# Raw tokens as the operand of the first five weight units, with the norm weight folded into the weight tiles

## The diff under test

Units 0 to 4 (`iq` and `ik`) now multiply raw tokens `r_hi`, `r_lo`; the norm weight is multiplied into their weight tiles by GpSimd (unit 1 by VectorE), and the factor of each token, `rb`, into the sums by VectorE. The tokens are turned once: ScalarE copies the first half of each block to `x`, GpSimd adds `r_hi` and `r_lo` to make the second. The factor comes from squares of `x` chunk by chunk, added by VectorE and summed over partitions by TensorE after unit 0. While units 1 to 4 run, VectorE forms the normalised rows chunk by chunk and subtracts their upper part, and ScalarE rounds them to `h_hi`; unit 5 (`q`) is the first to use them. TensorE multiplies ones by ones (`warm`) before and between the turns. Several buffers lie elsewhere, and the DMA of the weight of the norm is now eight rows of 128, beside the row in `prm`.

```diff
 
     def w_in(kind, j, cols=P):
-        return (kind, j, [("w_in", 0, DC, W_AT[kind] + P * j, cols, "h", 0)])
+        operand = "r" if kind in ("iq", "ik") else "h"
+        return (kind, j, [("w_in", 0, DC, W_AT[kind] + P * j, cols, operand, 0)])
 
     def square(kind, j, weight, operand, chunks=DC):
         return (kind, j, [(weight, 0, chunks, P * j, P, operand, 0)])
...
 
     jobs = [("h", TT, 0), ("h", TT, 1)] + [("h", t, k) for t in range(TT) for k in range(2)]
-    jobs += [("x", t, k) for t in range(TT) for k in range(2)] + ["xs", "prm"]
+    jobs += ["prm"]
     jobs += [("iks", n) for n in range(4)] + ["lines_a", "lines_b", "selT"]
     jobs += ["ik"] + [("idx", s) for s in range(NH * (TT - 1))] + ["iwcol", "sidx"]
     jobs += [("kout", t) for t in range(TT + 1)]
...
     nbuf = hmul + [place(f"nbuf{i}", [P, T], F32, "tail", 4 * T * i) for i in range(2)]
 
-    xtok = place("xtok", [P, TT + 1, D], F32, "act_hi")
-    lines = place("lines", [NH, LW], F32, "act_hi", 22656)
+    xtok = place("xtok", [P, TT + 1, D], F32, "h_hi")
+    r_hi = place("r_hi", [P, DC, T], F32R, "qT")
+    r_lo = place("r_lo", [P, DC, T], F32R, "act_hi", 8704)
+    gain8 = place("gain8", [DC, P], F32, "tail")
+    gainT = place("gainT", [P, DC])
+    lines = place("lines", [NH, LW], F32, "vtok")
     idxp = place("idxp", [P, NB * NPG, 2, HD], F32, "act_lo")
     iks = place("iks", [P, NB, PAST], F32, "act_lo", 8192)
     prm = place("prm", [NR, D], F32, "act_lo", 17408)
     onehot = place("onehot", [NBUCK, LW], F32, "act_lo", 21504)
     relb = place("relb", [NBUCK, NH], F32, "act_lo", 24064)
-    junk = place("junk", [P, D], F32, "iqT")
-    xn = place("xn", [P, TT + 1, D], F32, "qT")
 
     relu = [place(f"relu{i}", [P, SEQ], F32, "act_lo", 17920 + 2048 * i) for i in range(2)]
     iqbd = place("iqbd", [P, NB, NS], F32, "act_hi")
...
 
-            sp.dma_start(prm[R_MIX:R_MIX + 1, :], a["norm_mix"]).then_inc(gain_in, 16)
...
                 sp.dma_start(xtok[:, t, :], a["x_prompt"][0, P * t:P * (t + 1), :]).then_inc(x_in[t], 16)
...
                     return
-                _, _, (_, _, rc, _, cc, _, _) = UNITS[n]
-                act.wait_ge(w_loaded[n % RING], 16 * (n // RING + 1 + it))
+                _, _, (_, _, rc, _, cc, operand, _) = UNITS[n]
+                if operand != "r":
+                    act.wait_ge(w_loaded[n % RING], 16 * (n // RING + 1 + it))
+                elif n == 1:
+                    act.wait_ge(w_gain_v, 1)
+                else:
+                    act.wait_ge(w_gain_p, n + 1)
                 if n >= RING:
                     act.wait_ge(w_used, n - RING + 1 + 4 * it)
                 sc.copy(whi[:, n % RING, 0:rc, 0:cc], wraw[:, n % RING, 0:rc, 0:cc]).then_inc(w_hi, 1)
...
@@ -638,57 +652,59 @@
             def root(dst, src, signal):
                 sc.activation(dst, src, ACT.Sqrt).then_inc(signal, 1)
 
-            def start_square(i):
-
-                t = start_order[i]
-                rows = P if t < TT else NS
-                act.wait_ge(x_in[t], 16)
-                if i:
-                    act.wait_ge(sq_done, i)
-                sc.activation(junk[0:rows, :], xtok[0:rows, t, :], ACT.Square,
-                              accum_out=stat[0:rows, t:t + 1]).then_inc(sq_done, 1)
-
-            def start_root(i):
-                t = start_order[i]
-                rows = P if t < TT else NS
-                act.wait_ge(rstd_v, i + 1)
-                root(stat[0:rows, 16 + t:17 + t], stat[0:rows, 8 + t:9 + t], rstd_a)
-
-            def start_hi(t):
-                for k in range(2):
-                    got_job(act, ("h", t, k))
-                    dst, src = turned(("h", t, k), h_hi)
-                    sc.copy(dst, src).then_inc(h0_hi, 1)
-
-            def raw_out(t, k):
-                got_job(act, ("x", t, k))
-                dst, src = turned(("x", t, k), x)
-                read_job(sc.copy(dst, src), ("x", t, k))
+            def raw_hi(t, k):
+
+                job = ("h", t, k)
+                got_job(act, job)
+                if k == 0:
+                    dst, src = turned(job, x)
+                    sc.copy(dst, src).then_inc(x_ok_a, 1)
+                dst, src = turned(job, r_hi)
+                sc.copy(dst, src).then_inc(h0_hi, 1)
+
+            def first_weights(k):
+
+                act.wait_ge(w_gain_p, k + 1)
+                chunks = slice(DC // 2 * k, DC // 2 * (k + 1))
+                sc.copy(whi[:, 0, chunks, :], wraw[:, 0, chunks, :]).then_inc(w_hi if k else w0_hi, 1)
+
+            def start_square(c):
+
+                if c == 0:
+                    act.wait_ge(x_ok_a, TT + 1)
+                elif c == DC // 2:
+                    act.wait_ge(x_ok_p, TT + 1)
+                if c >= 2:
+                    act.wait_ge(s_add, c - 1)
+                sc.activation(sqt[c % 2][:], x[:, c, :], ACT.Square).then_inc(s_sq, 1)
+
+            def start_root():
+
+                act.wait_ge(s_mean, 1)
+                root(rb[:], rb[:], s_root)
+                act.wait_ge(s_root, 1)
+                sc.copy(held[:, :, 0:HT], two(rb[:])).then_inc(s_root, 1)
+
+            def normal_hi(c):
+                act.wait_ge(hn_ok, c + 1)
+                sc.copy(h_hi[:, c, :], hmul[c % 2][:]).then_inc(hn_hi, 1)
 
             act.wait_ge(pool_const, 1)
             sc.activation(stat[:, 32:33], stat[:, 33:34], ACT.Sqrt)
-            start_square(0)
-            start_square(1)
-            start_root(0)
-            start_root(1)
-            start_square(2)
-            start_root(2)
-            start_hi(TT)
-            start_square(3)
-            start_root(3)
-            start_hi(0)
-            start_square(4)
-            start_root(4)
-            start_hi(1)
-            start_hi(2)
-            round_weights(0)
-            start_hi(3)
+            for t in (TT, 0, 1, 2):
+                raw_hi(t, 0)
+                raw_hi(t, 1)
+            raw_hi(TT - 1, 0)
+            first_weights(0)
+            raw_hi(TT - 1, 1)
+            first_weights(1)
+            for c in range(DC // 2):
+                start_square(c)
             round_weights(1)
+            for c in range(DC // 2, DC):
+                start_square(c)
             round_weights(2)
-            for t in range(TT):
-                raw_out(t, 0)
-            got_job(act, "xs")
-            read_job(sc.copy(x[:, :, SEQ:T], bank("xs")[:, 0:DC * NS].rearrange("p (c s) -> p c s", s=NS)), "xs")
+            start_root()
             round_weights(3)
 
             def decay_start():
@@ -700,8 +716,9 @@
 
             n = 0
             for t in tiles_of("iq"):
-                got_tile(act, t)
-                read_tile(sc.copy(two(iqT[:, t, :]), acc(t)), t)
+                if t < 2:
+                    for c in range(DC // 2 * t, DC // 2 * (t + 1)):
+                        normal_hi(c)
                 round_weights(n + RING)
                 n += 1
                 if n == 2:
...
@@ -713,10 +730,9 @@
                         dst = iks[:, 2 * k:2 * k + 2, :].rearrange("p b s -> p (b s)")
                         read_job(sc.copy(dst, bank(("iks", k))), ("iks", k))
             t = tiles_of("ik")[0]
-            got_tile(act, t)
-            link(sc.copy(two(ikw[0:HD + NH, :]), acc(t)[0:HD + NH]))
-            sc.copy(two(ik2[0:HD, :]), acc(t)[0:HD])
-            read_tile(sc.copy(two(ik2[HD:P, :]), acc(t)[0:HD]), t)
+            act.wait_ge(ik_ok, 1)
+            sc.copy(ik2[0:HD, :], ikw[0:HD, :])
+            read_tile(sc.copy(ik2[HD:P, :], ikw[0:HD, :]), t)
             round_weights(n + RING)
             n += 1
 
...
@@ -1162,57 +1178,71 @@
 
             v.memset(ones[:], 1.0).then_inc(ones_ok, 1)
 
-            def start_inverse(i):
-
-                t = start_order[i]
-                rows = P if t < TT else NS
-                dve.wait_ge(sq_done, i + 1)
-                inverse_mean(stat[0:rows, 8 + t:9 + t], stat[0:rows, t:t + 1]).then_inc(rstd_v, 1)
-
-            def start_scale(i):
-
-                t = start_order[i]
-                rows = P if t < TT else NS
-                dve.wait_ge(rstd_a, i + 1)
-                if i == 0:
-                    dve.wait_ge(gain_ok, 1)
-                v.scalar_tensor_tensor(xn[0:rows, t, :].rearrange("p (a b) -> p a b", a=2),
-                                       xtok[0:rows, t, :].rearrange("p (a b) -> p a b", a=2),
-                                       stat[0:rows, 16 + t:17 + t], held[0:rows, :, :], ALU.mult, ALU.mult)\
-                    .then_inc(xn_ok0, 1)
-
-            halves = [("h", t, k) for t in (TT, 0, 1, 2, 3) for k in range(2)]
-
-            def start_lo(t):
-                for k in range(2):
-                    job = ("h", t, k)
-                    dve.wait_ge(h0_hi, halves.index(job) + 1)
-                    dst, src = turned(job, h_lo)
-                    hi, _ = turned(job, h_hi)
-                    read_job(v.tensor_tensor(dst, src, hi.bitcast(F32), ALU.subtract), job)
-
```

(206 more changed lines are left out.)

## The computation

```python
def _rmsnorm(x, g):
    xf = x.astype(jnp.float32)
    y = xf * lax.rsqrt(jnp.mean(xf * xf, axis=-1, keepdims=True) + EPS)
    return (y * g.astype(jnp.float32)).astype(x.dtype)
...
    h = _rmsnorm(x, norm_mix)
    z = h @ w_in
    xr, gr, q, k, v, iq, ik, iw, ga, gb = jnp.split(z, _split_points(), axis=-1)
```

## The kernel as it stood

| | |
|---|---|
| median of 3 runs | 1031.86 us (1031.24 to 1032.01) |
| span of the profiled execution | 1030.5 us |
| TensorE products | busy 1005.6 us, 98% |
| VectorE | busy 498.5 us, 48% |
| GpSimd | busy 443.8 us, 43% |
| ScalarE | busy 421.1 us, 41% |

### Its profile

The page is one execution under the profiler, slowest core; times in us unless marked ns, Lnnn a source line. Parts: engine busy times, 40 slices in busy tenths (PEclk is TensorE's granted clock), DMA queues, the critical chain, the costliest instruction groups (busy, mean ns, idle before and its releaser), DMA issues.

```text
span 1030.5 us, 19288 instructions
## 1 busy us (share of the span) xinstructions
PE 1005.6 (98%) x7845; PEld 960.3 (93%) x7845; DVE 498.5 (48%) x780; ACT 421.1 (41%) x715; POOL 443.8 (43%) x301
## 2 busy tenths in 40 slices
PE   6999999999999999999999999999999999999997
PEld 4986998789999899899999999999999999999997
DVE  5126899588995335423554343333001333334475
ACT  5324233688985343333334322232122223233545
POOL 2423441176787445434532543333444333334440
PEclk9999999999999999999999999999999999999999
DMA  6633365542231344033262422322233232132502
GB/s 189 199 53 82 99 188 174 157 143 63 82 102 39 93 103 103 22 97 91 62 188 84 138 87 83 100 62 77 80 111 102 85 100 66 52 89 60 151 15 88
DMA packets 168751, 101.98 MB, mean 99 GB/s; under 512 B 12626, under 2 KB 160754, under 8 KB 168418
## 3 DMA queue, kind: packets, MB, share of 16 engines
q1 hardware_dynamic: 168674, 100.91, 34.6%
HBM read 93.26 MB, written 7.63 MB: 98 GB/s over the span
## 4 chain that ended last, share of the span: by engine, by line
PE 92%; DVE 2%; DMA 2%; ACT 2%; issue 1%; SPq 0%; POOL 0%; DVEq 0%; ACTq 0%; POOLq 0%
PE psD L1942 81%; PE psX L1890 2%; PE psX L2137 1%; PE psX L2206 1%; PE held L2230 1%; PE held L1890 1%; PE psD L2334 1%; PE psX L2024 1%; DMA x<-x_saved 1%; DMA wraw<-in_w_in 0%; DVE xn L1179 0%; DMA xtok<-in_x_prompt 0%; PE held L2094 0%; PE held L2151 0%; DMA ptok<-in_p_sample 0%
## 5 line engine op out<-in xcount | busy, mean ns | idle before, releaser
L1734 POOL TENSOR_TENSOR wlo<-wraw,whi 128x1024 fp32r<-128x1024 f32 (+4 forms) x216 | 387.9, 1808 | 509.8 <-ACT whi L636 504.7
L1942 PE MATMUL psD<-h_hi,whi 128*128 128x272 f32 (+1 forms) x1584 | 337.3, 294 | 0.6 <-POOL wlo L1734 0.5
L1942 PE MATMUL psD<-h_hi,wlo 128*128 128x272 f32 (+1 forms) x1584 | 328.9, 289 | 0.0
L1942 PE MATMUL psD<-h_lo,whi 128*128 128x272 f32 (+1 forms) x1584 | 328.3, 289 | 0.0
L1942 PEld LDWEIGHTS psD<-h_hi,whi 128*128 128x128 f32 (+1 forms) x1584 | 249.9, 189 | 12.1 <-issue 9.1
L636 ACT CAST whi<-wraw 128x1024 fp32r<-128x1024 f32 (+4 forms) x165 | 154.9, 939 | 239.6 <-PE psD L1942 220.6
L1942 PEld LDWEIGHTS psD<-h_lo,whi 128*128 128x128 f32 (+1 forms) x1584 | 249.7, 189 | 0.0
L1942 PEld LDWEIGHTS psD<-h_hi,wlo 128*128 128x128 f32 (+1 forms) x1584 | 248.5, 189 | 0.0
L1942 PE MATMUL psD<-act_hi,whi 128*128 128x272 f32 x672 | 140.6, 290 | 0.9 <-DVE act_lo L1499 0.5
L1942 PE MATMUL psD<-act_hi,wlo 128*128 128x272 f32 x672 | 139.1, 288 | 0.0
L1942 PE MATMUL psD<-act_lo,whi 128*128 128x272 f32 x672 | 138.6, 288 | 0.0
(11 more groups left out here) (282 smaller groups left out, 1003.8 us busy)
## 6 DMA issues: line engine op xcount, KB each, us to landing
wraw<-in_w_in SPq DMA_DIRECT2D x48, 512.0 KB, 4.5
wraw<-in_w_ffn_gate SPq DMA_DIRECT2D x22, 512.0 KB, 3.8
wraw<-in_w_ffn_up SPq DMA_DIRECT2D x22, 512.0 KB, 3.8
wraw<-in_w_ffn_down SPq DMA_DIRECT2D x16, 384.0 KB, 3.3
wraw<-in_w_ffn_down SPq DMA_DIRECT2D x16, 320.0 KB, 3.2
kpg<-in_cache_k SPq DMA_DIRECT2D x16, 256.0 KB, 3.0
wraw<-in_w_rnn_out SPq DMA_DIRECT2D x8, 512.0 KB, 4.5
wraw<-in_w_o SPq DMA_DIRECT2D x8, 512.0 KB, 6.2
```

The costliest lines, as they stand in the source:

```text
L1734: ins = g_.tensor_tensor(wlo[:, s, r0:r1, 0:cc], wraw[:, s, r0:r1, 0:cc], whi[:, s, r0:r1, 0:cc].bitcast(F32), ALU.subtract)
L1942: ins = te.matmul(psD[0:cc, b0 + half, 0:HT], w[:, s, c, 0:cc], m[:, k0 + c, HT * half:HT * (half + 1)], start=(part == 0 and c == 0 and w ...
```

## Measured

The kernel now needs 0.68% more time.

The changed kernel takes 1039.49 us (median, 1038.95 to 1039.7) against 1031.93 us for the kernel before on the same chip: a ratio of 1.0068, with a 95% interval from 1.0054 to 1.0083. It is 7.6 us slower where a gain of 8 us had been forecast. The profiled executions have spans of 1037.6 and 1030.5 us.

The account below looks back on a forecast made before the run. TensorE, busy 98% of the span, was taken to bound the kernel. 1031.9 - 10 (unit 1 ending earlier) + 2 (key unit held up) = 1023.9 us, 8 times in 10 between 1020.5 and 1028.7.

Parts of the forecast that it names:

- The step that failed: Before unit 1: its wait for eight squares and adds was put as ending near 25.3 us.
- strongest way to slower: New VectorE and GpSimd elementwise operations each over 2 us, unit 1 starting near 33, query tile 2 near 60: 1035 us.
- A second loss: At the key unit: VectorE's normalised chunks, some 2.3 us each, end near 49 and hold it up about 2 us.
- the stop of 5.8 us: In unit 1: products stop at 33.73 for 40 turns of raw tokens and resume at 39.53; this goes.
- The ring of a block: Before unit 0: turn 0.97, two ScalarE reads at 0.59, lower part 0.69; with hand-overs 3.0 us a block, from 5.9.
- half of block 3: Before unit 0: the first half of token block 3 is ready near 17.2 us.
- GpSimd as the feeder of unit 0: At unit 0: GpSimd delivers the last quarter near 22 us, and unit 0 ends near 24, against about 30.0.
- the forecast of 8 us net: Whole kernel: unit 1 ends near 33, 10 us earlier than 42.73, less 2 us given back at the key unit.

Follow-up runs that it names:

- both losses undone: The changed kernel with the squares written to PSUM and ScalarE's page copies ahead of the weight rounding: 1026.25 us, ratio 0.9942 to the kernel before.

## Afterwards

### Why the prediction was wrong

**The main cause: the adds of the squares, stretched by GpSimd.** The changed kernel needs the sum of squares of all tokens before anything that TensorE multiplied from raw tokens can be scaled. Seven adds of 128 x 544 on VectorE, with both operands in SBUF, ran beside GpSimd's multiplications and subtractions of weight tiles. They took from 21.99 to 36.2 us, 14.21 us, and TensorE waited 8.7 us for them. With the squares written to PSUM (and the products of ones moved to another bank, nothing else changed) each add took 0.72 us, the wait was 1.0 us and the kernel took 1030.5 us and not 1039.5. With the operands in SBUF as they were and GpSimd standing still (its lower part of unit 1 then ahead of the multiplications), four adds took 0.74 us each, and the kernel took 1032.0 us. These two runs show the cause from both sides.

**The step that failed** is the time at which the squares and adds were taken to be done, "near 25.3". It counted an add at about its own length; it measured 2.2 to 2.7 us for the last four, and the end came 11 us later. The slow adds are 8.4 us of that, for with the squares in PSUM they ended at 27.9. The rest is not the adds' doing: VectorE's multiplication of unit 1's weights, 2.0 us right before them, has no time in the prediction. The prediction had the size at hand, a subtraction between SBUF tiles with a mean of 2.23 us in the feed-forward stage, but used it for the normalised chunks and not for the adds, which run while GpSimd has no pause. Its "strongest way to slower" did say that new elementwise operations take over 2 us each, for 1035 us, and gave slower 0.06. It was near the mechanism, but had unit 1 start at 33 where it started at 37.85; only the operations that met GpSimd were that slow. On the chunks it was too much: the eight subtractions took 0.72 to 2.47 us, 1.05 on average, as GpSimd was mostly idle by then. An operation of this kind took 0.7 us without GpSimd and up to 2.7 beside it, so here its price hangs on what GpSimd does at that time.

**A second loss was mis-sized, and put to the wrong engine.** The prediction gave back 2 us at the key unit for VectorE's late end of the normalised chunks, near 49 us; they ended near 59. The stretch from the first turn of the indexer pages to the key unit's first product grew from 5.3 to 9.6 us (60.70 - 55.42 and 68.12 - 58.57). What held it longest, 3.5 us of TensorE's time, was ScalarE, with 4.9 us of weight rounding, parameters and a table load in its list between the last chunk and the first page copy. With the page copies moved ahead of those, and the copy of the parameters ahead of the last four chunks, the kernel took 1035.5 us, 4.0 less, with VectorE as late as before. With both losses undone it took 1026.3 us.

**A term that was left out** is the reciprocal of the token factors: 3.55 us for 128 x 544, where another VectorE operation of that shape took 0.72. Before the change the reciprocals were of one column each, 0.16 us. It stands in the chain between the sums and the first scaled tile, and was put down as nothing. What it is worth in the kernel's time was not measured: no run makes it shorter.

**What was right.** Turning each block once does remove the stop of 5.8 us between the two halves of unit 1. The ring of a block (turn, upper part, lower part) took 2.6 us where 3.0 was said (a turn of half a block took 0.64 us and not 0.97), but it began at 7.34 and not 5.9, behind products of ones. The two nearly cancel: half of block 3, said to be ready near 17.2, was ready at 18.1, and unit 0 began at 18.81, behind GpSimd's lower weights. GpSimd as the feeder of unit 0 was seen, with its last quarter at 25.4 us and not 22; only 1.2 us of that is the adds' doing, for with the squares in PSUM it came at 24.2. With both losses undone the kernel is 5.9 us faster than before, so the forecast of 8 us net was too high as well: unit 1 ended at 35.2 and not 33, which is 7.5 us gained there and not 10, and a wait behind a late load of weights takes 1.7 us (0.9 before).

**Where the sums stand in TensorE's list was not the cause.** With the multiplication of ones by the added squares moved behind unit 1, unit 1 started 7.3 us earlier (30.57 against 37.85) and the kernel took 1040.8 us: TensorE waited 5.2 us at unit 2 for the read of query tile 0, which needs the token factor, and the sums themselves came 3 us later. Nor were the products of ones around the turns of weight: without them the kernel took 1039.5 us.

**The clock added to the bill.** TensorE had no product from 27.6 to 36.3 us. The granted clock was 0.57 in 30 to 35 us and 0.50 in 35 to 40 us, the latter being 1.2 GHz of 2.4. The four products of the sums then took 2.18 us; with a wait of 1.0 us before them they took 1.18. Unit 1 lasted 7.7 us (37.85 to 45.54), against 6.3 us (28.71 to 35.01) in the kernel with the squares in PSUM. So in this stretch about 1.0 + 1.4 of the 9.0 us by which that kernel is faster are the clock's. Further on the clock worked the other way: the 72 products from the key unit on took 11.7 us there and 10.7 in the changed kernel.

### What to carry to other kernels

Before moving work to VectorE, look at what GpSimd does in that same stretch: where VectorE would read two operands from SBUF, put one of them in PSUM, or let GpSimd pause; here the same add took 0.72 us or up to 2.69. When a factor is deferred to the sums, time the whole chain that makes it, the reciprocal included, for it now gates the release of every accumulator; moving only the wait does not help. And when a new long job is put into the list of an engine that works in order, look at what stands behind it, and who waits for that.

### What the runs showed of the hardware

- Two engines that exclude each other both lose. With VectorE's adds in SBUF, GpSimd's multiplication and lower part of a full tile took 2.38 and 2.82 us; with the squares in PSUM 1.91 and 2.39 us. Making GpSimd stand still for 4.0 us was worth 7.5 us to the changed kernel, and left it 1.5 us behind the one with the squares in PSUM.
- A reciprocal of 128 x 544 in float32 on VectorE took 3.55 us, about five times the 0.72 us of a multiplication and addition of that shape.
- The products behind the page turns ran at half clock at first in all these kernels but one, and this is a cost of its own. The 72 products from the key unit on took 10.73 us in the changed kernel and 10.68 us before, but 9.13 us with both losses undone, where the granted clock was 1.00 from 50 to 70 us, against 0.74 in 60 to 70 us in the changed kernel. What decides it stays open, and it is not the spacing of the turns alone: with only the page copies moved ahead, TensorE's waits among the turns were the same as with both losses undone (0.24, 0.74 and 0.15 us), and yet the clock was 0.50 from 65 to 67 us and the 72 products took 10.65 us.
